# Block-product parts prepared three products ahead, the begin of the wide layers reordered, and two of four weight sums per pair moved to GpSimd

## What was changed

The parts of a block product's weights are written three products ahead on ScalarE and VectorE; the first product of a chunk whose parts are not written by then gets its own call. Of the four weight sums, 5 and 6 stay on VectorE and 7 and 3 are computed by GpSimd right after sum 6 of the same pair, under a semaphore of their own. GpSimd's issues of the modulation loads, which ran in a loop of their own, now stand between the sums. At the begin of a wide layer, some weight parts, the feature passes (`whole`) and the turned halves (`turned`) change their order on ScalarE and VectorE. What is computed stays the same.

```diff
--- before.py
+++ after.py
@@ -168,7 +168,7 @@
     def last_uses(self, u):
 
         if u in self.pair_before:
-            return ("w_lo", (u, 2)), ("w_sum", (u, 3))
+            return ("w_lo", (u, 2)), ("w_sum_late", (u, 3))
         if u - 1 in self.pair_before:
             return (("w_lo", (u - 1, 4)),)
         return (("w_lo", u),)
@@ -1175,7 +1175,7 @@
         if type(u) is int:
             AC.wait_ge(*on(f"load{u % 3}", u))
         elif u[1] in (3, 5, 6, 7):
-            AC.wait_ge(*on("w_sum", u))
+            AC.wait_ge(*on("w_sum" if u[1] in (5, 6) else "w_sum_late", u))
         else:
             tile = u[0] + (u[1] == 4)
             AC.wait_ge(*on(f"load{tile % 3}", tile))
@@ -1333,6 +1333,10 @@
         up, nj, c0 = FIRST["up", l, ch], CHUNKS[l][ch], start(l, ch)
         js, order = range(plain(l, ch), nj), halves_order(l, ch)
 
+        def ahead(n):
+            j, i = order[n]
+            return up + 2 * j, i
+
         def place(j):
             s = side(l, j, nj)
             return M.WK[2 * s], M.WK[2 * s + 1], half_banks(PS, s)
@@ -1375,9 +1379,11 @@
             j, i = order[q - 1] if q else (None, None)
             if i in (1, 5, 6) or i == 3 and l > 0:
                 keep(j, i)
-            if q < len(order) - 2:
-                refill(W.after((up + 2 * order[q][0], order[q][1]), 2))
-            if q == len(order) - 1:
+            if q == 0 and ch:
+                refill(ahead(2))
+            if q + 3 < len(order):
+                refill(ahead(q + 3))
+            if q == len(order) - 2 + len(order) % 2:
                 refill(FIRST["down", l, ch])
             if ch == 0 and q == 1:
                 turned_high(l, 3)
@@ -1419,6 +1425,8 @@
                 jj, u, s = c0 + j, up + 2 * j, side(l, j, nj)
                 SG, HF = M.WK[2 * s], M.WK[2 * s + 1]
                 refill(W.after(u, 2))
+                if l in HALVED and jj:
+                    refill(W.after(u, 3))
                 AC.wait_ge(*on("product", u))
                 if jj:
                     AC.wait_ge(*on("up_taken", (l, jj - 1)))
@@ -1427,14 +1435,16 @@
                     AC.activation(SG[:, 0:n], gate[:, 0:n], ACT.Silu).then_inc(*on.up("gate_taken", (l, jj)))
                 else:
                     AC.activation(SG[:, 0:n], gate[:, 0:n], COPY, scale=M.CW[:, l - 2, jj, 1:2]).then_inc(*on.up("conv_mid", (l, jj)))
+                    if l in HALVED and jj == 0:
+                        whole(f"{l}b", l, [(1, k) for k in range(4)])
                     AC.wait_ge(*on("gate_taken_conv", (l, jj)))
                     AC.activation(SG[:, 0:n], SG[:, 0:n], ACT.Silu).then_inc(*on.up("gate_silu", (l, jj)))
                 if jj == 0 and ada is not None and l not in HALVED:
                     AC.wait_ge(*on("cb_load", ada))
                     AC.activation(M.CB[:, :, :], M.CB[:, :, :], ACT.Silu).then_inc(*on.up("cb", ada))
                 if l in HALVED and jj == 0:
-                    whole(f"{l}b", l, [(1, k) for k in range(KT)])
-                refill(W.after(u, 3))
+                    whole(f"{l}b", l, [(1, k) for k in range(0 if l < 2 else 4, KT)])
+                refill(W.after(u, 4 if l in HALVED and jj else 3))
                 AC.wait_ge(*on("up_taken", (l, jj)))
                 AC.activation(M.DH[l][:, j, 0:n], HF[:, 0:n], COPY).then_inc(*on.up("d_hi", (l, jj)))
                 if l in HALVED and jj == 0:
@@ -2052,26 +2062,28 @@
 
     def weight_sum(u, i):
 
-        up, gate, SF, before = M.WR[u % 3], M.WR[(u + 1) % 3], M.SF, W.pair_before[u]
-        if before is not None and i != 7:
+        up, gate, before = M.WR[u % 3], M.WR[(u + 1) % 3], W.pair_before[u]
+        if before is not None:
             VE.wait_ge(*on("w_lo", (before, i)))
-            if i == 6:
-                VE.wait_ge(*on("w_sum", (before, 3)))
         if i == 5:
             VE.wait_ge(*on(f"load{(u + 1) % 3}", u + 1))
-            a, b, op = gate[:, 0:H], gate[:, H:2 * H], ALU.add
+            VE.tensor_tensor(M.SF[0][:, :], gate[:, 0:H], gate[:, H:2 * H], ALU.add).then_inc(*on.up("w_sum", (u, 5)))
         else:
             VE.wait_ge(*on(f"load{u % 3}", u))
-            VE.wait_ge(*on("w_sum", (u, {6: 5, 7: 5, 3: 6}[i])))
-            a, b, op = {6: (SF[0][:, :], up[:, 0:H], ALU.subtract), 7: (up[:, 0:H], gate[:, 0:H], ALU.subtract),
-                        3: (up[:, H:2 * H], SF[1][:, :], ALU.subtract)}[i]
-        VE.tensor_tensor(M.raw((u, i)), a, b, op).then_inc(*on.up("w_sum", (u, i)))
+            VE.wait_ge(*on("w_sum", (u, 5)))
+            if before is not None:
+                VE.wait_ge(*on("w_sum_late", (before, 3)))
+            VE.tensor_tensor(M.SF[1][:, :], M.SF[0][:, :], up[:, 0:H], ALU.subtract).then_inc(*on.up("w_sum", (u, 6)))
 
     def halves(l, ch, ada):
 
         up, nj, c0 = FIRST["up", l, ch], CHUNKS[l][ch], start(l, ch)
         js, order, segs = range(plain(l, ch), nj), halves_order(l, ch), segments(l)
         slots = ada_slots(ada)
+
+        def ahead(n):
+            j, i = order[n]
+            return up + 2 * j, i
 
         def place(j):
             s = side(l, j, nj)
@@ -2137,15 +2149,15 @@
                 join(j, 4)
             if i == 2:
                 join(j, 2)
-            if i == 5 and j < js[-1]:
-                weight_sum(up + 2 * (j + 1), 7)
             if i == 3 and l == 0:
                 multiply(j, 1)
             if l == 0 and i == 6 and j > js[0]:
                 multiply(j - 1, 0)
-            if q < len(order) - 2:
-                refill(W.after((up + 2 * order[q][0], order[q][1]), 2))
-            if q == len(order) - 1:
+            if q == 0 and ch:
+                refill(ahead(2))
+            if q + 3 < len(order):
+                refill(ahead(q + 3))
+            if q == len(order) - 2 + len(order) % 2:
                 refill(FIRST["down", l, ch])
             if ch == 0 and q == 1:
                 turned_low(l, 3)
@@ -2159,8 +2171,6 @@
                     conv(j - 1)
                 if i == 2 and j > js[0]:
                     conv_multiply(j - 1)
-            if i == 1 and (ch or j > js[0]):
-                weight_sum(up + 2 * j, 3)
             if (i == 2 and j > js[0] or i == 7 and j == js[0]) and j < js[-1]:
                 weight_sum(up + 2 * (j + 1), 5)
                 weight_sum(up + 2 * (j + 1), 6)
@@ -2190,10 +2200,12 @@
             for j in range(plain(l, ch)):
                 jj, u, s = c0 + j, up + 2 * j, side(l, j, nj)
                 SG, HF = M.WK[2 * s], M.WK[2 * s + 1]
-                refill(W.after(u, 2))
                 if l in HALVED and jj == 1:
                     turned_low(l, 2)
                     turned_low(l, 0)
+                refill(W.after(u, 2))
+                if l in HALVED and jj == 1:
+                    refill(W.after(u, 3))
                 if l > 1:
                     cw, gate = M.CW[:, l - 2, jj, :], gate_place(PS, jj)
                     VE.wait_ge(*on("conv_mid", (l, jj)))
@@ -2209,23 +2221,24 @@
                     ada_tiles(ada, slots["up", ch, j][:1])
                 if l in HALVED and jj == 0:
                     turned(l, 0)
-                    turned(l, 1)
-                else:
+                if l not in HALVED:
                     refill(W.after(u, 3))
                 VE.wait_ge(*on("product", u + 1))
                 VE.wait_ge(*on("gate_silu" if l > 1 else "gate_taken", (l, jj)))
                 if jj:
                     VE.wait_ge(*on("d_lo", (l, ch, j - 1) if j else (l, ch - 1, CHUNKS[l][ch - 1] - 1)))
                 VE.tensor_tensor(HF[:, 0:n], SG[:, 0:n], PS[1][:, 0:n], ALU.mult).then_inc(*on.up("up_taken", (l, jj)))
-                if l in HALVED and jj == 0:
-                    refill(W.after(u, 3))
-                    turned(l, 2)
-                    turned(l, 3)
+                if l in HALVED:
+                    refill(W.after(u, 3 + jj))
+                    if jj == 0:
+                        turned(l, 1)
+                        turned(l, 2)
+                        turned(l, 3)
                 VE.wait_ge(*on("d_hi", (l, jj)))
                 VE.tensor_tensor(M.DL[l][:, j, 0:n], HF[:, 0:n], M.DH[l][:, j, 0:n].bitcast(F32),
                                  ALU.subtract).then_inc(*on.up("d_lo", (l, ch, j)))
                 if l in HALVED and jj == 0:
-                    for i in (5, 6, 7, 3):
+                    for i in (5, 6):
                         weight_sum(up + 4, i)
                     turned_low(l, 1)
                 if ada is not None and l not in HALVED:
@@ -2236,7 +2249,6 @@
                 turn = l in HALVED and ch < LAST[l] and m == KT - 1
                 if turn:
                     refill(W.after(first + m, 2))
-                    weight_sum(FIRST["up", l, ch + 1], 7)
                 down(l, ch, m, segs, PS[m % 2 if m else 2])
                 if not turn:
                     refill(W.after(first + m, 2))
@@ -2666,7 +2678,7 @@
     last_norm()
 
 
-def pool_program(PO, M, on, dram):
```

(36 more changed lines are left out.)

## The program it belongs to

```python
def swiglu(h, w_in, w_out):                       # layers 0 and 1
    gate, up = jnp.split(h @ w_in, 2, axis=-1)    # 1024 x 5632
    return (jax.nn.silu(gate) * up) @ w_out       # 2816 x 1024

def conv_ffn(h, w_up, conv_w, w_down):            # layers 2 and 3
    up = h @ w_up
    a, b = up[..., :D_FF_2], up[..., D_FF_2:]
    return (jax.nn.silu(dwconv3(a, conv_w)) * b) @ w_down
...
    x = x + mx[5] * swiglu(modulate(rms_norm(x, norm2_g[i]), mx[3], mx[4]), ffn_w_in[i], ffn_w_out[i])
...
    m = jax.nn.silu(cvec) @ w_ada + b_ada         # 6144 modulation values of a layer
```

## Baseline

| | us |
|---|---|
| median of three runs | 3388.13 (3387.37 to 3392.31) |
| the profiled execution | 3387.22 |
| its span | 3385.9 |
| busy: TensorE (PE) | 3248.2 (96%) |
| busy: VectorE (DVE) | 2157.2 (64%) |
| busy: ScalarE (ACT) | 1397.2 (41%) |
| busy: GpSimd (POOL) | 223.1 (7%) |

### Its profile

One profiled execution on the slowest core, in us unless ns is written; L12 is line 12 of the kernel. 1 busy time (PEld: TensorE's weight loads), 2 busy tenths in 40 slices (PEclk: granted clock), 3 DMA queues, 4 the chain that ended last, 5 costly groups with the idle time before them and its releaser, 6 DMA issues.

```text
span 3385.9 us, 45127 instructions
## 1 busy us (share of the span) xinstructions
PE 3248.2 (96%) x17822; PEld 2764.7 (82%) x17822; DVE 2157.2 (64%) x3582; ACT 1397.2 (41%) x2261; POOL 223.1 (7%) x336
## 2 busy tenths in 40 slices
PE   6998999999999999999999999989999999999998
PEld 4787789999978888878888886879988987678887
DVE  4677477887765554568657466477888865654444
ACT  4567463333444334342223335353333443542333
POOL 0001200000010000003001000100000010010001
PEclk9999999999999999999999999999999999999999
DMA  5500123444221221216544211123444231123232
GB/s 212 220 23 2 38 75 125 132 142 137 87 90 50 96 77 50 90 69 200 172 149 150 84 45 51 45 78 121 138 125 128 92 101 57 44 82 99 91 101 83
DMA packets 98689, 334.39 MB, mean 99 GB/s; under 512 B 11872, under 2 KB 16768, under 8 KB 95024
## 3 DMA queue, kind: packets, MB, share of 16 engines
q1 hardware_dynamic: 77072, 252.63, 22.3%
q0 software_dynamic: 21408, 78.88, 7.5%
HBM read 329.37 MB, written 2.10 MB: 98 GB/s over the span
## 4 chain that ended last, share of the span: by engine, by line
PE 80%; DVE 10%; ACT 6%; issue 3%; DMA 0%; POOL 0%; DVEq 0%; ACTq 0%; POOLq 0%
PE PS L586 41%; PE PS L793 11%; PE PS L693 6%; PE PS L843 2%; PE PS L998 2%; PE PS L595 2%; PE PS L969 2%; DVE WL L1787 2%; ACT WH L1184 1%; PE PS L911 1%; PE PS L926 1%; PE PS L630 1%; PE PS L1113 1%; PE PS L899 1%; PE PS L1071 1%
## 5 line engine op out<-in xcount | busy, mean ns | idle before, releaser
L1184 ACT ACTIVATE WH<-WR 128x1024 fp32r<-128x1024 f32 (+3 forms) x520 | 444.3, 859 | 976.6 <-PE PS L586 747.8
L1787 DVE TENSOR_TENSOR WL<-WR,WH 128x1024 fp32r<-128x1024 f32 (+3 forms) x520 | 509.4, 980 | 438.3 <-ACT WH L1184 437.8
L586 PE MATMUL PS<-HH,WH 128*128 128x512 f32 (+1 forms) x1544 | 526.1, 373 | 13.3 <-DVE WL L1787 11.0
L586 PE MATMUL PS<-HH,WL 128*128 128x512 f32 (+1 forms) x1544 | 521.7, 370 | 0.0
L586 PE MATMUL PS<-HL,WH 128*128 128x512 f32 (+1 forms) x1544 | 520.9, 369 | 0.0
L586 PE MATMUL PS<-D,WH 128*128 128x512 f32 x1648 | 421.5, 361 | 0.3 <-DVE D L2225 0.2
L586 PEld LDWEIGHTS PS<-HH,WH 128*128 128x128 f32 x1544 | 269.6, 188 | 74.4 <-DVE WL L1787 15.8
L586 PEld LDWEIGHTS PS<-D,WH 128*128 128x128 f32 x1648 | 275.5, 188 | 52.5 <-DVE D L2225 2.0
L586 PEld LDWEIGHTS PS<-HH,WL 128*128 128x128 f32 x1544 | 268.9, 188 | 50.3
L586 PEld LDWEIGHTS PS<-HL,WH 128*128 128x128 f32 x1544 | 268.2, 188 | 50.9 <-issue 1.0
L586 PE MATMUL PS<-D,WL 128*128 128x512 f32 (+1 forms) x824 | 257.2, 360 | 0.0
(11 more groups left out here) (369 smaller groups left out, 6100.9 us busy)
## 6 DMA issues: line engine op xcount, KB each, us to landing
WR<-in_win SPq DMA_DIRECT2D x176, 512.0 KB, 3.5
AT<-in_adat POOLq DMA_DIRECT2D x144, 512.0 KB, 3.9
WR<-in_wret SPq DMA_DIRECT2D x64, 512.0 KB, 3.6
WR<-in_zin SPq DMA_DIRECT2D x36, 512.0 KB, 3.5
WR<-in_wdn SPq DMA_DIRECT2D x32, 448.0 KB, 3.3
WR<-in_wdn SPq DMA_DIRECT2D x48, 256.0 KB, 2.7
WR<-in_wdn SPq DMA_DIRECT2D x32, 320.0 KB, 2.9
AR<-in_ada SPq DMA_DIRECT2D x8, 1024.0 KB, 9.6
```

The lines of the kernel that those rows point to most:

```text
L586: mm = PE.matmul(dst[:, a:b], w(u)[:, k * P:(k + 1) * P], h[:, k, a:b], start=(k == 0 and i == 0), stop=(k == nk - 1 and i == 2))
L1184: AC.activation(M.hi(u), M.raw(u), COPY).then_inc(*on.up("w_hi", u))
L1787: VE.tensor_tensor(M.lo(u), M.raw(u), M.hi(u).bitcast(F32), ALU.subtract).then_inc(*on.up("w_lo", u))
```

## Forecast, written ahead of the run

TensorE, busy 3248.2 of 3385.9 us, sets the end, so only its gaps can be won: 15 us (low parts), 1 us (joins) and 3 us (begins), less 4 us of side effects, give 3388.1 - 15 = 3373 us, range 3362 to 3387 us.

## On the chip

The edit cost 1.2% of the run time.

The changed kernel takes 3430.38 us (median of four runs, 3428.77 to 3432.97) against 3387.97 us for the kernel before on the same chip. The ratio is 1.0121, with a 95% interval of 1.0109 to 1.0133. That is 42.4 us slower, where 15 us faster was forecast.

A forecast was written before the change was run, and what follows sets the result against it.

The forecast's parts named there:

- TensorE is nearly full in the block products: Block products of layers 0 and 2: TensorE works 277.45 of 280 and 364.53 of 380 us; only its gaps can be won.
- the term of 4 us: GpSimd's modulation loads queue behind its sums and ScalarE waits for sums of 1.66 in place of 0.69 us: 4 us lost.
- none of GpSimd's new work lies on the chain that ends last: GpSimd takes 80 sums, 133 us, in idle time; 3.3 us of sums fit a pair's 14 us of products.
- The other side that the prediction named: GpSimd and VectorE slow one another, or tiles come late: about 0.5 us per pair, 3392 us; no chance of its own.
- The relief of VectorE, 55 us: Two sums per pair leave VectorE: 80 instructions of 0.685 us, 55 us.
- The third product of lead: Block products: some 2 us more lead exceeds most low-part waits (0.8 us on average), winning 15 of 19.7 us.
- The begin: Begin of the two wide layers: reordered parts win 3 us of the plain products' waits.

## Looking back

### Why the prediction was wrong

The prediction was 3373 us. Measured were 3430.38 us against 3387.97 us before. It held that TensorE is nearly full in the block products and that only its gaps can be won or lost. That held in the main: the block products waited 62.0 us, 23.0 us before the change. TensorE's own work became 8.2 us longer besides, which the prediction did not have.

**The main cause is the order of GpSimd's queue.** The change put each pair's loads of modulation tiles behind two sums on GpSimd. In the pair that was followed a load starts only after VectorE's sum 6 and 2.9 us of GpSimd sums, and lands 4.0 us later. VectorE waited 40.6 us in all for these tiles, with low parts that TensorE needs standing behind them in its fixed order. With nothing altered but the loads put ahead of the sums, the changed kernel took 3396.07 us, 6.9 us over the kernel before in place of 42.4 us: 35.5 us of the loss. With the two sums and the loads alone moved in the kernel before (two products of lead, the old begin) the same exchange was worth 50.2 us (3448.42 to 3397.64 us, each against its kernel before). It takes the wait for sum 6 and the sums' duration together: with the wait alone the kernel before took 3392.97 us, 4.4 us more.

**The failed step is the term of 4 us that was taken back for side effects on GpSimd: loads that queue behind the sums, and ScalarE waiting for slower sums.** The loads alone cost 35.5 us; ScalarE's waits for GpSimd's sums were only 1.4 us. The mechanism was named but not followed on the timeline: tiles are loaded only two ahead, some pairs use two tiles at once, and 0.70 + 1.28 + 1.64 + 4.04 = 7.7 us from the start of sum 6 is more than three of the 2.1 us products. The prediction held that none of GpSimd's new work lies on the chain that ends last; in the trace after, the DMA of AT is 2% of that chain and was 0% before. The other side that the prediction named, slowed instructions or late tiles, was this mechanism, but at 0.5 us for each of the 40 pairs and an end at 3392 us it was too small too.

**The relief of VectorE, 55 us, was right in its size and was eaten up.** The sums were taken away, but four groups of instructions that run beside GpSimd's became 49.4 us longer, and VectorE's busy time went from 2157.2 to 2162.6 us. With unread subtractions on GpSimd added to the kernel before, low parts of the raw tiles (WR) took 795 ns in place of 686 ns, and the time rose by 26.2 us. The Trainium skill, "SBUF — State Buffer", section "Who interferes with whom", says that a VectorE instruction with two inputs in SBUF contends with a GpSimd instruction that reads SBUF, and that one with at most one does not, outside its two-port modes. The trace agrees: low parts of the weight sums (SF) went from 690 to 859 ns, and the join, which has one input in PSUM, from 551 to 549 ns.

**The third product of lead was to win 15 of 19.7 us of waits for low parts; the time shows no gain.** With the lead of three and the new begin kept and all four sums on VectorE, the kernel took 3389.69 us against 3389.17 us. The prediction took the mean wait of 0.8 us for the size of most waits, but 8.8 us of the 19.7 us stand at the begins of layers 0 and 2, one wait of 5.3 us among them. The waits of the block products for a low part at these two begins, first before the change (layer 0, layer 2):

```profile
PE PS L793 <- DVE WL L1787: 3.0, 3, 1.6
PE PS L793 <- DVE WL L1787: 5.8, 2, 5.3
```

and with all four sums on VectorE (layer 0, layer 2):

```profile
PE PS L793 <- DVE WL L1797: 5.0, 1, 5.0
PE PS L793 <- DVE WL L1797: 5.7, 1, 5.7
```

Behind the begins the waits for low parts did vanish, 10.8 us in 21 waits of layer 2. But over both layers 13.1 us of new waits for joins and kept copies came in their place. That both engines walk one fixed order, so that work moved forward pushes other work back, is the likely reason; no run shows it by itself. The run with all sums on VectorE computes sums 7 and 3 directly behind sum 6, sooner than the kernel before, so it doesn't part the lead from that placement. Beside GpSimd's late loads, the lead of three and the new begin together did help: 42.4 us of loss with them, 59.3 us with two and the old begin. With punctual loads they made no clear difference (6.9 us of loss with them, 9.1 us without).

**The begin was to win 3 us; it won about 2 us.** It is measured here from the first product of the wide layer's feed-forward to the first block product of the second pair, a point behind all waits of the begin in both kernels. In layer 0 that was 56.2 us before (435.4 to 491.6) and 57.8 us with all sums on VectorE and the new begin (435.3 to 493.1); in layer 2 it was 62.2 us (2195.6 to 2257.8) and 58.9 us (2200.0 to 2258.9). In sum 118.4 and 116.7 us. An interval that ends at the first block product would mislead: the longest wait of layer 2, 5.3 us, stood behind that product before, and with the new begin a wait of 5.7 us stands ahead of it. From the second pair to the last block product the same two profiles have 871.7 us before (422.9 and 448.8) and 872.1 us (423.6 and 448.5): nothing is won there. This rests on one profile each, and the begin was not run by itself.

What stays open is how the 6.9 us of the changed kernel with punctual loads come about. In its profile they lie in layer 2 from the second pair on (455.7 us, 448.8 before) and not at the begins (117.7 us for the two together, 118.4 before). With all sums on VectorE that stretch was 448.5 us, and with GpSimd's sums, punctual loads, two products of lead and the old begin it was 455.3 us. So they come with GpSimd's sums and not with the lead or the begin. That they are VectorE's lengthened instructions is likely and was not shown alone. No run has the old begin beside the lead of three.

### What to carry to other kernels

Work given to an idle engine stands in front of all that this engine already does, its DMA issues above all: put the issues ahead of the new work (here that gave back 35.5 us), and follow one load from its last release to its first use before taking it to be free. Before moving elementwise work from VectorE to GpSimd, count which VectorE instructions with two SBUF inputs will run beside it, since their lengthening can be nearly as large as what was moved (49.4 of 55 us here). A wait that ends last can be shortened by an earlier start only if what is pushed back isn't waited for next.

### What the runs showed of the hardware

GpSimd's 128x512 subtraction took 1.27 us at its shortest and up to 2.78 us, VectorE's 128x512 one 0.69 us alone; beside one another both were longer. At the begin of layer 0 of the changed kernel the two sums ran beside three 128x1536 subtractions of VectorE, and these took 7.23 us together where three took 1.75 + 3.42 us before. The rows of GpSimd and VectorE in the changed kernel's timeline, and then those of VectorE in that of the kernel before:

```profile
472.38 2.72 POOL L2712 TENSOR_TENSOR WR<-WR,WR 128x512 f32<-128x512 f32 x1 [40.55 <-DVE SF L2076]
475.07 2.78 POOL L2715 TENSOR_TENSOR SF<-WR,SF 128x512 f32<-128x512 f32 x1
```

```profile
472.22 7.23 DVE L2061 TENSOR_TENSOR XL<-XF,XH 128x1536 fp32r<-128x1536 f32 x3
```

```profile
475.53 1.75 DVE L2051 TENSOR_TENSOR XL<-XF,XH 128x1536 fp32r<-128x1536 f32 x1
477.80 3.42 DVE L2051 TENSOR_TENSOR XL<-XF,XH 128x1536 fp32r<-128x1536 f32 x2
```

So neither engine's work was free: 2.1 us more on VectorE (7.23 - 5.17), and 2.9 us more on GpSimd (2.72 + 2.78 against two of 1.28).

A wait of TensorE also cost time behind it. In the kernel before TensorE sat idle 5.32 us at the begin of layer 2, until 2246.97 us. From 2247 to 2251 us its granted clock was 0.50, the level of 1.2 GHz, though it worked without a gap, and from 2253 to 2257 us it was 1.00, the level of 2.4 GHz; matmuls started 0.32 us apart in the first stretch and 0.17 us apart in the second. Where the waits of the block products grew most, by 42.8 us with GpSimd's sums and loads alone, TensorE's busy time grew by 23.8 us as well.
